# Token halves at the norm passages of a two-layer encoder trunk, with the pre-norm's sum on the pool engine

**Profile.** One profiled execution on the slowest core, in us unless ns is written; L12 is line 12 of the kernel. 1 busy time (PEld: TensorE's weight loads), 2 busy tenths in 40 slices (PEclk: granted clock), 3 DMA queues, 4 the chain that ended last, 5 costly groups with the idle time before them and its releaser, 6 DMA issues.

```text
span 1945.3 us, 24754 instructions
## 1 busy us (share of the span) xinstructions
PE 1909.2 (98%) x9136; PEld 1543.7 (79%) x9136; DVE 1006.3 (52%) x1429; ACT 723.1 (37%) x1134; POOL 209.9 (11%) x433
## 2 busy tenths in 40 slices
PE   8999999999999999999999999999998999999998
PEld 6888888877667888888878888887875778888887
DVE  5664432387657544432376544335876574444323
ACT  4333332255654433332243333223565453333321
POOL 2831000023100000000056100000131000000000
PEclk9999999999999999999999999999998999999999
DMA  6334343351213333343333433333502123333331
GB/s 176 108 106 127 97 119 98 85 158 55 55 46 85 104 95 96 96 118 102 99 89 98 131 98 109 105 94 98 161 25 66 55 86 99 97 97 104 109 90 44
DMA packets 330954, 188.55 MB, mean 97 GB/s; under 512 B 6996, under 2 KB 325432, under 8 KB 329848
## 3 DMA queue, kind: packets, MB, share of 16 engines
q1 hardware_dynamic: 324008, 168.13, 30.1%
q0 software_dynamic: 5824, 18.79, 3.5%
q10 hardware_dynamic: 1040, 0.52, 0.1%
HBM read 175.72 MB, written 11.67 MB: 96 GB/s over the span
## 4 chain that ended last, share of the span: by engine, by line
PE 95%; ACT 2%; DVE 2%; issue 1%; DMA 0%; DVEq 0%; ACTq 0%
PE ps L559 19%; PE ps L561 18%; PE ps L560 18%; PE ps L696 8%; PE ps L695 8%; PE ps L694 8%; PE ps L587 2%; PE ps L588 2%; PE ps L592 2%; PE ps L905 1%; PE ps L882 1%; PE ps L863 1%; DMA raw<-in_ffn_gate 0%; PE ps L639 0%; PE ps L855 0%
## 5 line engine op out<-in xcount | busy, mean ns | idle before, releaser
L1494 DVE TENSOR_TENSOR wl<-raw,wh 128x1024 fp32r<-128x1024 f32 (+1 forms) x265 | 350.6, 1324 | 755.9 <-ACT wh L1046 754.7
L559 PE MATMUL ps<-xh,wh 128*128 128x512 f32 x1552 | 612.4, 395 | 2.4 <-DVEq L1692 1.3
L561 PE MATMUL ps<-xh,wl 128*128 128x512 f32 x1552 | 605.3, 390 | 0.0
L560 PE MATMUL ps<-xl,wh 128*128 128x512 f32 x1552 | 605.2, 390 | 0.0
L1046 ACT ACTIVATE wh<-raw 128x1024 fp32r<-128x1024 f32 (+1 forms) x265 | 301.1, 1137 | 658.7 <-PE ps L696 341.6
L559 PEld LDWEIGHTS ps<-xh,wh 128*128 128x128 f32 x1552 | 292.0, 188 | 67.9 <-issue 3.5
L561 PEld LDWEIGHTS ps<-xh,wl 128*128 128x128 f32 x1552 | 291.8, 188 | 61.6
L560 PEld LDWEIGHTS ps<-xl,wh 128*128 128x128 f32 x1552 | 292.1, 188 | 60.1 <-issue 1.2
L694 PE MATMUL ps<-Hh,wh 128*128 128x512 f32 x704 | 274.0, 389 | 0.0
L696 PE MATMUL ps<-Hh,wl 128*128 128x512 f32 x704 | 273.9, 389 | 0.0
L695 PE MATMUL ps<-Hl,wh 128*128 128x512 f32 x704 | 273.9, 389 | 0.0
(11 more groups left out here) (327 smaller groups left out, 1803.7 us busy)
## 6 DMA issues: line engine op xcount, KB each, us to landing
raw<-in_ffn_up SPq DMA_DIRECT2D x88, 512.0 KB, 3.8
raw<-in_ffn_down SPq DMA_DIRECT2D x64, 704.0 KB, 4.6
raw<-in_ffn_gate SPq DMA_DIRECT2D x87, 512.0 KB, 3.8
raw<-in_w_in SPq DMA_DIRECT2D x28, 512.0 KB, 4.8
raw<-in_w_out SPq DMA_DIRECT2D x16, 512.0 KB, 3.9
xrow<-in_x SPq DMA_DIRECT2D x2, 1024.0 KB, 8.7
ssm_t<-evict POOLq DMA_DIRECT2D x8, 256.0 KB, 3.1
ssm_v<-evict POOLq DMA_DIRECT2D x8, 256.0 KB, 2.7
```

What stands on the lines that cost most here:

```text
L559: pe.matmul(bank, w_tile(True, slot, kw), xh[:, kx, :], start=first, stop=False)
L560: pe.matmul(bank, w_tile(True, slot, kw), xl[:, kx, :], start=False, stop=False)
L561: return pe.matmul(bank, w_tile(False, slot, kw), xh[:, kx, :], start=False, stop=last)
L1494: V.tensor_tensor(w_low(slot, k0, nk), raw[:, slot4, 0:nk - k0, :], w_high(slot, k0, nk).bitcast(F32), ALU.subtract).then_inc(w_split, 1)
```

**Timings so far.**

- median of three runs: 1944.38 us (1943.01 to 1945.26)
- the profiled execution's own time: 1947.21 us
- its span: 1945.3 us
- mean granted tensor-engine clock in that span: 0.99
- PE busy: 1909.2 us (98%), 9136 matmuls
- PEld (weight loads) busy: 1543.7 us (79%)
- DVE busy: 1006.3 us (52%)
- ACT busy: 723.1 us (37%)
- POOL busy: 209.9 us (11%)

**Task.**

```python
D_MODEL, SEQ, DEPTH, D_FF = 1024, 512, 2, 2816

def rms_norm(x, g):
    return x * lax.rsqrt(jnp.mean(x * x, axis=-1, keepdims=True) + EPS) * g

def swiglu(x, w_gate, w_up, w_down):
    return (jax.nn.silu(x @ w_gate) * (x @ w_up)) @ w_down

for l in range(DEPTH):
    h = h + 0.5 * rms_norm(swiglu(rms_norm(h, g[0]), ffn1_gate[l], ffn1_up[l], ffn1_down[l]), g[1])
    m = hybrid_mixer(rms_norm(h, g[2]), w_in[l], ..., w_out[l])
    h = h + rms_norm(m, g[3])
    h = h + 0.5 * rms_norm(swiglu(rms_norm(h, g[4]), ffn2_gate[l], ffn2_up[l], ffn2_down[l]), g[5])
```

**Change tried.** At each of the five passages the tokens are taken in two halves of 256. The last output tile is multiplied first for the first 256 tokens and then for the others, into two banks; for the feed-forward blocks both units of that tile (66 half products each) are halved, for the output projection its one unit (48). While the second half is multiplied, the first half's squares are summed, its root is taken, and the first three feature tiles get their new residual and high and low parts for these tokens. `first_four` then multiplies those three tiles for the first half, with the post-norm's sum of the second half placed behind the first tile, and afterwards for the second half (72 half products in each of the two); tiles 3 to 7 go at full width. The spin run falls away behind the feed-forward blocks and has 8 instead of 18 matmuls behind the output projection. The pre-norm's squares are made between the high parts instead of behind them and are added up by the pool engine. The pre-norm's product with ones moves: in the feed-forward blocks behind unit 4 instead of in front of it, in the mixer into the unit behind `first_four`, after three of its eight tiles. The next two units behind the first four (or five) are both split ahead of that root instead of one ahead of it and one behind it. Slots of the first units and some banks are assigned anew. The passage into the very first block and the end of the kernel stay as they were.

```diff
-FIRST = (((0,), ALL4), ((1,), ALL4), ((2,), ALL4), ((3,), ALL4), ((4,), ALL4), ((5,), ALL4),
-         ((6, 7), (0,)), ((6, 7), (1,)), ((6, 7), (2,)), ((6, 7), (3,)))
+HALVED = 3
+FIRST_HALF, SECOND_HALF = slice(0, SEQ // 2), slice(SEQ // 2, SEQ)
+FIRST = (((3,), ALL4), ((4,), ALL4), ((5,), ALL4), ((6, 7), (0,)), ((6, 7), (1,)), ((6, 7), (2,)), ((6, 7), (3,)))
@@ def gu_slot / in_slot / out_slot / out_bank / ahead @@
-    return u % 2 if u >= 4 else (0, X_SIG, X_QA, X_ROT)[u] if s else (0, X_SIG, 1, X_QA)[u]
+    if u >= 4:
+        return u % 2
+    return ((0, X_SIG, X_QA, X_ROT) if s else (0, X_SIG, 1, X_QA))[u] if s % 3 == 0 else (X_QA, X_SIG, X_ROT, 1)[u]
-    return (0, X_SIG, X_QA, X_QA, X_ROT)[u] if u < 5 else (u + 1) % 2
+    return (X_SIG, 0, X_QA, X_QA, X_ROT)[u] if u < 5 else (u + 1) % 2
-    return (1, 0, X_ROT, X_QA)[i] if i < 4 else i % 2
+    return (1, 0, X_ROT, X_QA)[i] if i < 4 else (i + 1) % 2
-    return (6, 1, 2, 3, 4, 5, 2, 3)[d]
+    return (6, 1, 2, 3, 4, 5, 2, 5)[d]
-    since = ((2, 4, 4, 5, 6, 5, 7) if pi == 1 else (2, 4, 4, 5, 4, 6) if s else (2, 4, 3, 4, 4, 3))[i]
+    since = ((6, 3, 4, 5, 6, 4, 7) if pi == 1 else (5, 4, 6, 5, 5, 2) if pi else (2, 4, 4, 5, 4, 6) if s else (2, 4, 3, 4, 4, 3))[i]
+        LAST = ((5, FIRST_HALF), (7, SECOND_HALF))
+        SPIN_BANK = 4
@@ tensor engine @@
+                if s:
+                    for cols_h in (FIRST_HALF, SECOND_HALF):
+                        first = cols_h is FIRST_HALF
+                        for k in range(HALVED):
+                            if first:
+                                pe.wait_ge(x_hi0, (s - 1) * HALVED + k + 1)
+                            else:
+                                pe.wait_ge(x_hi, xn * KD + k + 1)
+                            for u in ALL4:
+                                if u not in seen:
+                                    seen.add(u)
+                                    pe.wait_ge(w_split, cols[u][0] + RAW_SLOTS + 1)
+                                bank = ps[u][:, cols_h]
+                                pe.matmul(bank, w_tile(True, cols[u][1], k), xh[:, k, cols_h], start=(first and k == 0), stop=False,
+                                          skip_group_check=True)
+                                pe.matmul(bank, w_tile(False, cols[u][1], k), xh[:, k, cols_h], start=False, stop=False,
+                                          skip_group_check=True)
+                            if first and k == 0:
+                                post_sum_second(s - 1)
+                            if first:
+                                pe.wait_ge(x_rdy0, (s - 1) * HALVED + k + 1)
+                            else:
+                                pe.wait_ge(x_rdy, xn * KD + k + 1)
+                            for u in ALL4:
+                                pe.matmul(ps[u][:, cols_h], w_tile(True, cols[u][1], k), xl[:, k, cols_h],
+                                          start=False, stop=False, skip_group_check=True)
...
-                pre_norm(s)
+                if s == 0:
+                    pre_norm(s)
-            def post_norm(dn):
-
-                pe.wait_ge(y_used, dn + KD + 1)
-                pe.matmul(ps[POST_BANK][:, :], ones[:, :], acc[:, :], start=True, stop=False)
-
-                pe.wait_ge(sq_rdy, dn + KD)
-                pe.matmul(ps[POST_BANK][:, :], ones[:, :], sq[:, 1, :], start=False, stop=True).then_inc(post_sum, 1)
-                if dn + KD < DEPTH * 3 * KD:
-                    spin(PRE_BANK, SPIN_HOLE)
+            def post_sum_tiles(s):
+
+                pe.wait_ge(y_used, s * KD + KD + 1)
+                pe.matmul(ps[POST_BANK][:, :], ones[:, :], acc[:, :], start=True, stop=False, skip_group_check=True)
+
+            def post_sum_first(s):
+
+                pe.wait_ge(sq_h0, s + 1)
+                pe.matmul(ps[POST_BANK][:, FIRST_HALF], ones[:, :], sq[:, 1, FIRST_HALF], start=False, stop=True,
+                          skip_group_check=True).then_inc(post_h0, 1)
+
+            def post_sum_second(s):
+
+                pe.wait_ge(sq_rdy, s * KD + KD)
+                pe.matmul(ps[POST_BANK][:, SECOND_HALF], ones[:, :], sq[:, 1, SECOND_HALF], start=False, stop=True,
+                          skip_group_check=True).then_inc(post_sum, 1)
                     unit_x(n0 + u, gu_slot(u), ps[2 * gu_pair(u // 2) + u % 2][:, :])
+                    if u == 4 and l * 3 + pi:
+                        pre_norm(l * 3 + pi)
+                def half_products(f, k, slot, b, cols_h):
+                    bank = ps[b][:, cols_h]
+                    pe.matmul(bank, wh[:, slot, k, :], Hh[:, f, cols_h], start=(f == 0), stop=False, skip_group_check=True)
+                    pe.matmul(bank, wh[:, slot, k, :], Hl[:, f, cols_h], start=False, stop=False, skip_group_check=True)
+                    return pe.matmul(bank, wl[:, slot, k, :], Hh[:, f, cols_h], start=False, stop=(f == KF - 1),
+                                     skip_group_check=True)
+
+                def down_halves(i, slot):
+
+                    s = l * 3 + 2 * f_ffn
+                    if i == 2:
+                        for k in range(KH):
+                            for b, cols_h in LAST:
+                                mm = half_products(k, k, slot, b, cols_h)
+                        mm.then_inc(unit_done, 1)
+                        return
+                    post_sum_tiles(s)
+                    for k in range(KH):
+                        mm = half_products(KH + k, k, slot, *LAST[0])
+                    mm.then_inc(d_half, 1)
+                    for k in range(KH):
+                        if k == SUM_AT_K[0]:
+                            post_sum_first(s)
+                        mm = half_products(KH + k, k, slot, *LAST[1])
+                    mm.then_inc(unit_done, 1)
...
+                    project(m, (lambda: pre_norm(l * 3 + 1)) if m == 4 else None)
@@ output projection, tensor engine @@
-                for d in range(4, KD):
+                for d in range(4, KD - 1):
                     if d >= 6:
 
                         pe.wait_ge(y_used, l * (3 * KD) + KD + d - 1)
                     unit_x(l * U_LAYER + U_OUT + d, out_slot(d), ps[out_bank(d)][:, :])
-                post_norm(l * (3 * KD) + KD)
+                d, slot = KD - 1, out_slot(KD - 1)
+                pe.wait_ge(y_used, l * (3 * KD) + KD + d + 1)
+                pe.wait_ge(w_split, l * U_LAYER + U_OUT + d + RAW_SLOTS + 1)
+                for b, cols_h in LAST:
+                    bank = ps[b][:, cols_h]
+                    for k in range(KD):
+                        if cols_h is SECOND_HALF and k == SUM_AT_K[1]:
+                            post_sum_tiles(l * 3 + 1)
+                            post_sum_first(l * 3 + 1)
+                        pe.matmul(bank, w_tile(True, slot, k), xh[:, k, cols_h], start=(k == 0), stop=False, skip_group_check=True)
+                        pe.matmul(bank, w_tile(True, slot, k), xl[:, k, cols_h], start=False, stop=False, skip_group_check=True)
+                        mm = pe.matmul(bank, w_tile(False, slot, k), xh[:, k, cols_h], start=False, stop=(k == KD - 1),
+                                       skip_group_check=True)
+                    mm.then_inc(d_half if cols_h is FIRST_HALF else unit_done, 1)
+                spin(SPIN_BANK, SPIN_HOLE)
@@ scalar engine @@
+            def x_half(s, d, cols_h, ready, count, done):
+
+                l, pi = s // 3, s % 3
+                act.wait_ge(ready, count)
+                act.activation(xh[:, d, cols_h], hT[:, d, cols_h], ACT.Copy,
+                               scale=prm[:, bass.ds(l * 48 + STAGE_GAIN[pi] * KD + d, 1)]).then_inc(done, 1)
+
+            def square_half(s, last_unit, which):
+
+                b, cols_h = LAST[which]
+                if which:
+                    act.wait_ge(unit_done, last_unit + SPLIT_SLOTS + 1)
+                else:
+                    act.wait_ge(d_half, s + 1)
+                    act.wait_ge(y_used, s * KD + KD)
+                act.activation(sq[:, 1, cols_h], ps[b][:, cols_h], ACT.Square).then_inc(sq_rdy if which else sq_h0, 1)
+
             def post_norm(s):
 
+                if s + 1 == 3 * DEPTH:
+                    act.wait_ge(post_sum, s + 1)
+                    root(ps[POST_BANK][:, 0:TOK], D_MODEL, rrow[:, :], ln_rdy, s * 2 + 2, post_r)
+                    return
+                l, pi = (s + 1) // 3, (s + 1) % 3
+                act.wait_ge(post_h0, s + 1)
+                root(ps[POST_BANK][:, FIRST_HALF], D_MODEL, rstd[:, FIRST_HALF], ln_h0, s + 1, post_r0)
+                x_half(s + 1, 0, FIRST_HALF, h_new0, s * HALVED + 1, x_hi0)
+                square_half(s, l * U_LAYER + STAGE_UNIT[pi] - 1, 1)
+                x_half(s + 1, 1, FIRST_HALF, h_new0, s * HALVED + 2, x_hi0)
                 act.wait_ge(post_sum, s + 1)
-                if s + 1 == 3 * DEPTH:
-                    root(ps[POST_BANK][:, 0:TOK], D_MODEL, rrow[:, :], ln_rdy, s * 2 + 2, post_r)
```

(176 more changed lines are left out.)

13 lines of the change are left out of this document (6 added, 7 removed).

**After the run.** The edit cost 2.0% of the run time.

The changed kernel takes 1985.05 us (median; 1979.63 to 1986.57), the kernel before 1944.82 us on the same chip: a ratio of 1.0202, 95% interval 1.0185 to 1.0219. It is slower by 40 us. The profiled execution's span is 1984.4 us.

What follows compares the result with a forecast made beforehand. Tensor engine bounds the kernel, held up by the passage where the change acts. Gain 17.1 us, less 5.7 for half products and 7.4 for waits: net 4 us, about 1940 us; 1939.5 us taken, range 1928 to 1951.

Steps and rivals of the forecast that it cites:

- The step that failed: Pre-norm's sum of squares on the pool engine, at the five passages: not mentioned among the costs, put at nothing.
- The second term: Unit 6 of three feed-forward blocks: pre-norm's product one unit later makes each wait 2.4 us, 7.4 us put in all.
- the price of a half product: Tensor engine at the passages: about 852 half products at 0.120 us replace 426 whole ones at 0.227, costing 5.7 us.
- strongest rival: Half products cost 0.13 us, weight load not hidden: halves cost 14 us, time 1949 us; chance of slower overall 0.20.
- The hole: Tensor engine's 5.80 us between sub-layers: 4.08 us given back at each of three feed-forward passages.
- late splits at the end of the first layer: Splits there delay the first square, taking about 0.7 us from the gain.
- From unit 4 of the output projection to the first product behind it: Two passages behind the output projection keep eight spin matmuls, 1.3 us, and give 2.8 us each.

**Why the prediction was wrong.**

The prediction said 1939.5 us, faster; the kernel took 1985.05 us against 1944.82, slower by 2.02%.

**The main cause: pool adds beside vector instructions.** With the pool engine adding only 16 instead of 512 tokens, and nothing else altered, the changed kernel took 1950.66 us, 1.0029 of the kernel before instead of 1.0202: 34 of the 40 us. A vector instruction that starts under a pool add of 512 tokens lasts 1.0 us longer (1.78 us instead of 0.69), seven in each of five passages; the vector engine's busy time fell from 1024.0 to 988.8 us with the narrow adds at the same count of instructions. The other way round, the pool sum and the squares between the high parts put alone into the kernel before cost 1.0093, 18 us; there the waits for low parts came to 7.1 us, in the changed kernel to 17.8 us. With the sum back on the vector engine, and the pre-norm's product back in front of unit 4, the changed kernel took 1943.92 us, 0.9985 of the kernel before.

**The step that failed** is a term that the prediction put at nothing without a reason: the pre-norm's sum on the pool engine. The prediction doesn't mention it among its costs. The sum is ready in time (in the first passage its last add ends at 414.01 us, and the product that reads it starts at 422.72 us), so the pool engine isn't late itself. What was missed is that the two engines don't run independently. A tile of the passage took the vector engine 1.98 us before (0.69 + 0.69 + 0.74 us, overlapped) and 2.72 us of products consume it; with one add per tile it needs about 3 us, an estimate from 1.98 and 1.0, so the first four units wait. The lead that the vector engine used to build up over the tiles turned into a debt.

The Trainium skill bears on this: SBUF — State Buffer, section "Who interferes with whom", says that a vector instruction with two inputs in SBUF contends with a pool instruction that reads SBUF, and that the contention is an exclusive lock rather than a shared rate. The traces agree: a vector product of 512 tokens that starts under a pool add, at 396.84 us, ends 0.54 us behind the add's end, close to its own 0.69 us, as if most of it had waited for that end.

The profile of the kernel before also had a sign of it. In the mixer's attention the pool engine makes five products and sums of 512 tokens from 454.93 to 461.33 us. The last two of them, and then the vector engine's timeline there:

```profile
458.82 1.27 POOL L2172 TENSOR_TENSOR hst<-hst,rot 128x512 f32<-128x512 f32 x1 [0.18 <-POOL rot L2171]
460.05 1.28 POOL L2173 TENSOR_TENSOR hst<-hst,rot 128x512 f32<-128x512 f32 x1
```

```profile
457.79 0.69 DVE L1788 TENSOR_REDUCE stat<-ps 128x2 f32<-128x512 f32 x1 [1.58 <-PE ps L857]
...
458.98 1.19 DVE L1807 TENSOR_SCALAR prob<-prob,stat 128x128 f32<-128x128 f32 x1
460.09 1.31 DVE L1810 TENSOR_SCALAR prob<-prob,stat 128x128 f32<-128x128 f32 x1
```

The two scalings take 1.19 and 1.31 us; the median of each of their lines over all its instructions is 0.35 us, mostly at twice that width. They aren't of the passage's form, with one tile and a column of factors instead of two tiles. The reduction from PSUM keeps its 0.69 us under the same pool instructions.

**The second term was right in kind and too small.** The prediction put three waits of 2.4 us at unit 6, the seventh weight unit of a feed-forward block, because the pre-norm's product had moved behind unit 4. The trace has three of 2.6 us. But behind the wait the tensor engine ran at 1.2 GHz: in the changed kernel, in the second feed-forward block, products start 0.43 us apart from 661.7 to 664.2 us instead of 0.227, and some 1.6 us are lost over eight products. With narrow adds, moving the product back in front of unit 4 took the time from 1.0029 to 0.9978 of the kernel before: about 10 us where 7.4 were put (three times 2.4 us would be 7.2). The same fall of the clock comes behind the waits for low parts in the first, second and fifth passages (the clock was 0.50 from 415.2 to 418.6 us), and is part of the 34 us.

**What held.** A half product takes 0.12 us, as put; the price of a half product was not the danger that the prediction named as its strongest rival. The hole closes as described: each of the three stretches from a feed-forward block's second projection to the first product behind it fell from 125.5 to 121.8 or 121.9 us, some 3.6 us, where 4.08 us less some 0.9 us for its half products was put. The 0.7 us put for late splits at the end of the first layer don't show: the stretch there gained as much as the others. From unit 4 of the output projection to the first product behind it, 27.58 us became 24.53, so 3.05 us were gained where 2.8 less 0.3 us for the half products were put.

**What stays open.** With narrow adds and the product back in front of unit 4 the kernel is at 0.9978 (0.9963 to 0.9993), 4 us faster, where the traced gains add up to more: 10.8 us from the three feed-forward passages and 6.1 us from the two output projections, less an estimated 2.4 us for the half products of the first four units (36 for each half, 72 in each passage) and 2.2 us for the second half's sum, which now stands among them (0.43 us each time). The missing 8 us are about what a lower clock costs. The mean granted clock of its ten executions was 0.986 to 0.992 (median 0.9885), that of the thirteen of the kernel before on the same chip 0.988 to 0.997 (median 0.994). The kernel before itself took 1936.61 us at 0.997 and 1949.27 us at 0.988, 1.4 us per thousandth, so this difference is worth some 8 us, an estimate. Where the stretches at 1.2 GHz fall differs between the two traces: the first mixer's attention has 13 us of it instead of 7, the second's some 14 in both, and the first feed-forward block, which lies ahead of every passage, has 7 us that the kernel before hasn't got. What lowers the clock there was not isolated. The tensor engine also waits 2.5 us for the reload of the state-space branch's output, which the kernel before doesn't. Such a wait, of 0.9 us, is also there with the pool sum alone in the kernel before, where the pre-norm's product is at its old place; its cause is open too.

**What to carry to other kernels.**

Work moved to the pool engine is free only if the vector engine isn't on the path at that time: here an add of 1.3 to 1.6 us on the pool engine, which relieved the vector engine of 0.69 us, held it up by 1.0 us. Before such a move, look in the trace for vector instructions that already run beside pool instructions and compare them with the median of their line. And look at which engine paces the stage: the passage left the vector engine 0.74 us of slack per tile, so 1.0 us more turned into waits, and the waits into stretches at half the clock.

**What the runs showed of the hardware that was not expected.**

- A two-input vector instruction under a pool add of 512 float32 tokens is longer by 1.0 us whether it has 256 or 512 tokens (1.49 us instead of 0.48, 1.78 us instead of 0.68): what it loses goes with the add's remaining time (1.24 us of the first add were left at 396.84), not with its own length. Under an add of 16 tokens with 0.16 us left, a product of 512 tokens took 0.71 us.
- The pool add is lengthened as well: five of the seven adds of the first passage take 1.46 to 1.61 us, the other two 1.28 and 1.29 us.
- One wait of some 2.5 us at unit 6 was followed by products at 1.2 GHz. In the changed kernel the tensor engine had been busy without a break from 642 to 658 us before it; with the narrow pool adds the same wait had the same effect after unbroken work from 596 to 640 us. The 5.8 us passages of the kernel before, in which the 18 unread matmuls leave 0.9 us of idle time, stayed at a granted clock of 1.00.
